# Attention output with tokens on partitions, and the attention tasks placed one projection block later

## The edit

`o` comes with tokens on partitions: `qe` and `scT` are loaded and the state and the values move, 256 wide. ScalarE makes the squares with their sums (`sq`) and the scaling (`sc`), GpSimd adds epsilon and takes the root, and TensorE turns the eight scaled blocks back (`tn`, two tasks of four). VectorE multiplies these from PSUM into the gates; the norm's weights go into the product for the output gate. `S` of a chunk moves behind `lv` 0 of the next. An accumulating task waits for the score that it uses and no longer for all scores made so far. The tasks are spread evenly over slots 4 to 22 (before: from 3 on, two in a slot at first), and slot 23 has `sq`, `sc`, `tn`, `tn` of the last chunk.

```diff
--- before.py
+++ after.py
@@ -151,8 +151,8 @@
         S = view(SB, D, "p (h v) -> p h v", h=H)
         qe = [view(QE + 512 * i, 512, "p (h t) -> p h t", h=H) for i in range(2)]
         kd = view(KD, 512, "p (h t) -> p h t", h=H)
-        o_t = view(OT, D, "p (b t) -> p b t", b=8)
-        o_sq = view(OSQ, D, "p (b t) -> p b t", b=8)
+        o_raw = view(OT, D)
+        o_n = view(OSQ, D)
         conv_sum = view(OT + 512, 512)
         sq_sum = view(KD, 512)
         diag4 = view(RST, 512, "p (h t) -> p h t", h=H)
@@ -344,31 +344,27 @@
             return wslot[m % NSLOTS]
 
 
-        tasks = [("kdm", 0), ("Sm", 0)]
+        tasks = [("kdm", 0)]
         for c in range(NT):
             body = [("lv", c, i) for i in range(7)] + [("diag", c)]
             if c:
-                body.insert(2, ("ss", c - 1))
-                body.insert(5, ("bc", c - 1))
-            if c < NT - 1:
-                body.append(("kd", c))
-            body.append(("o", c))
-            if c < NT - 1:
-                body.append(("S", c))
-            tasks += body
-        tasks += [("ss", NT - 1), ("bc", NT - 1)]
+                body[1:4] = [("sq", c - 1), ("lv", c, 1), ("sc", c - 1), ("lv", c, 2), ("tn", c - 1, 0), ("lv", c, 3), ("tn", c - 1, 1)]
+            body.insert(1, ("S", c - 1) if c else ("Sm", 0))
+            tasks += body + ([("kd", c)] if c < NT - 1 else []) + [("o", c)]
+        last_tasks = [("sq", NT - 1), ("sc", NT - 1), ("tn", NT - 1, 0), ("tn", NT - 1, 1)]
         e_tasks = [t for t in tasks if t[0] in ("kdm", "lv", "kd")]
-        s_tasks = [t for t in tasks if t[0] in ("kdm", "lv", "diag", "kd", "ss", "bc")]
+        SCORES = ("kdm", "lv", "diag", "kd", "tn")
+        s_tasks = [t for t in tasks + last_tasks if t[0] in SCORES]
         a_tasks = [t for t in tasks if t[0] in ("Sm", "o", "S")]
 
-        NSLOT = 24
+        NSLOT, FIRST_SLOT = 24, 4
         slots = [[] for _ in range(NSLOT)]
-        left = list(tasks)
-        for b in range(3, NSLOT):
-            n = 2 if b < 13 else -(-len(left) // (NSLOT - b))
-            for _ in range(min(n, len(left))):
-                slots[b].append(left.pop(0))
-        assert not left
+        on_pe = len([t for t in tasks if t[0] not in ("sq", "sc")])
+        n = 0
+        for t in tasks:
+            slots[FIRST_SLOT + n * (NSLOT - 1 - FIRST_SLOT) // on_pe].append(t)
+            n += t[0] not in ("sq", "sc")
+        slots[NSLOT - 1] = last_tasks
         GA_BLOCKS, OG_BLOCKS = range(0, 8), range(8, 16)
 
 
@@ -658,7 +654,9 @@
 
             def attend(t):
                 kind, c = t[0], t[1]
-                if kind in ("kdm", "lv", "diag", "kd", "ss", "bc"):
+                if kind in ("sq", "sc"):
+                    return
+                if kind in SCORES:
                     s = n_s[0]
                     n_s[0] += 1
                     bank = 4 + s % 2
@@ -682,30 +680,25 @@
                     for h in range(H):
                         m = pe.matmul(PS[:, bank, P * h:P * h + P], Kf[:, h, P * c:P * c + P], Qf[:, h, P * c:P * c + P],
                                       start=True, stop=True)
-                elif kind == "ss":
-                    pe.wait_ge(sem("o_sq"), c + 1)
-
-                    for j in range(8):
-                        m = pe.matmul(PS[:, bank, j // 2:j // 2 + 1], o_sq[:, j, :], ones[:, 0:1], start=(j % 2 == 0), stop=(j % 2 == 1))
-                elif kind == "bc":
-                    pe.wait_ge(sem("o_diag"), c + 1)
-                    m = pe.matmul(PS[:, bank, :], ones, view(RST, 512), start=True, stop=True)
-                if kind in ("kdm", "lv", "diag", "kd", "ss", "bc"):
+                elif kind == "tn":
+                    pe.wait_ge(sem("o_scaled"), c + 1)
+                    for h in range(H):
+                        m = pe.transpose(PS[:, bank, P * h:P * h + P], o_n[:, 512 * t[2] + P * h:512 * t[2] + P * h + P], ident)
+                if kind in SCORES:
                     m.then_inc(sem("score_done"), 1)
                     return
                 a = n_a[0]
                 n_a[0] += 1
                 if a >= 1:
                     pe.wait_ge(sem("acc_taken"), a)
-                pe.wait_ge(sem("score_taken"), n_s[0])
+                made_by = {"Sm": ("kdm", c), "S": ("kd", c), "o": ("diag", c)}[kind]
+                pe.wait_ge(sem("score_taken"), s_tasks.index(made_by) + 1)
                 if kind == "o":
                     pe.wait_ge(sem("qe_ready"), c + 1)
                     for h in range(H):
-                        for vb in range(2):
-                            j = 2 * h + vb
-                            o = PS[:, 6 + j // 4, P * (j % 4):P * (j % 4) + P]
-                            pe.matmul(o, S[:, h, P * vb:P * vb + P], qe[c % 2][:, h, :], start=True, stop=False)
-                            m = pe.matmul(o, V[:, c, P * j:P * j + P], scT[c % 2][:, h, :], start=False, stop=True)
+                        o = PS[:, 6 + h // 2, DV * (h % 2):DV * (h % 2) + DV]
+                        pe.matmul(o, qe[c % 2][:, h, :], S[:, h, :], start=True, stop=False)
+                        m = pe.matmul(o, scT[c % 2][:, h, :], V[:, c, DV * h:DV * h + DV], start=False, stop=True)
                 else:
                     rows = META if kind == "Sm" else P
                     vs = Vm if kind == "Sm" else V[:, c, :]
@@ -726,7 +719,7 @@
                 proj512(w, b % 4, hnT)
                 if b == 0:
                     meta_values(1)
-                if b == 3:
+                if b == FIRST_SLOT:
                     pe.wait_ge(sem("vm_taken"), 2)
 
                     pe.wait_ge(sem("ln_scaled"), 8)
@@ -1054,6 +1047,21 @@
                             ev = ev[:, :, 0:META]
                         act.activation(ev, ev, ACT.Exp, scale=-1.0 / TAU).then_inc(sem("e_exp"), 1)
                         n_e += 1
+                    if t[0] == "sq":
+                        c = t[1]
+                        act.wait_ge(sem("acc_taken"), a_tasks.index(("o", c)) + 1)
+                        if c:
+                            act.wait_ge(sem("score_done"), s_tasks.index(("tn", c - 1, 1)) + 1)
+                        for h in range(H):
+                            m = act.activation(o_n[:, DV * h:DV * h + DV], o_raw[:, DV * h:DV * h + DV], ACT.Square, scale=float(DV) ** -0.5,
+                                               accum_out=ss[:, h:h + 1])
+                        m.then_inc(sem("o_sq"), 1)
+                    if t[0] == "sc":
+                        c = t[1]
+                        act.wait_ge(sem("o_rstd"), c + 1)
+                        for h in range(H):
+                            m = act.activation(o_n[:, DV * h:DV * h + DV], o_raw[:, DV * h:DV * h + DV], ACT.Copy, scale=rs[:, h:h + 1])
+                        m.then_inc(sem("o_scaled"), 1)
                     if t[0] == "lv" and t[2] == 0:
                         c = t[1]
                         if c >= 2:
@@ -1223,13 +1231,10 @@
                     if t[0] == "lv" and t[2] == 0:
                         pool.wait_ge(sem("qe_exp"), c + 1)
                         pool.tensor_tensor(qe[c % 2], qe[c % 2], Qf[:, :, P * c:P * c + P], ALU.mult).then_inc(sem("qe_ready"), 1)
-                    if t[0] == "o":
-                        pool.wait_ge(sem("acc_taken"), a_tasks.index(t) + 1)
-                        if c >= 1:
-                            pool.wait_ge(sem("score_done"), s_tasks.index(("ss", c - 1)) + 1)
-                        pool.tensor_tensor(o_sq, o_t, o_t, ALU.mult).then_inc(sem("o_sq"), 1)
-                    if t[0] == "ss":
-                        rsqrt(rs[:, 0:H], "score_taken", s_tasks.index(t) + 1, "o_rstd")
+                    if t[0] == "sq":
+                        pool.wait_ge(sem("o_sq"), c + 1)
+                        link(pool.tensor_scalar(rs[:, 0:H], ss[:, 0:H], EPS, None, ALU.add))
+                        pool.tensor_tensor(rs[:, 0:H], rs[:, 0:H], nhalf.to_broadcast([P, H]), ALU.pow).then_inc(sem("o_rstd"), 1)
                 if b in GA_BLOCKS:
                     pool.wait_ge(sem("sgl_act"), 14 + b + 1)
                     pool.tensor_scalar(GT[:, b, :], GT[:, b, :], 1.0, None, ALU.add).then_inc(sem("ga_ready"), 1)
@@ -1458,21 +1465,12 @@
                             dve.wait_ge(sem("acc_done"), a_tasks.index(("o", c - 2)) + 1)
                         dve.copy_predicated(scT[c % 2], mk, bank).then_inc(sem("score_taken"), 1)
                         dve.wait_ge(sem("score_taken"), s + 1)
-                    elif kind == "ss":
-                        dve.tensor_scalar(rs[:, 0:H], PS[:, 4 + s % 2, 0:H], 1.0 / DV, EPS, ALU.mult, ALU.add).then_inc(sem("score_taken"), 1)
-                        diagonals("o_rstd", c + 1, "o_diag")
-                    elif kind == "bc":
-                        o4 = o_t.rearrange("p (h b) t -> p h b t", h=H)
-                        r4 = PS[:, 4 + s % 2, :].rearrange("p (h o t) -> p h o t", h=H, o=1).broadcast_to([P, H, 2, P])
```

(19 more changed lines are left out.)

## The program it belongs to

```python
    b = jnp.cumsum(ai, axis=2)
    ...
    o = (jnp.einsum('bhts,bhsv->bhtv', scores, vi)
         + jnp.einsum('bhtd,bhdv->bhtv', qi * jnp.exp(b), S))
    ...
    S = jnp.exp(b_last[:, :, 0, :])[..., None] * S + jnp.einsum('bhsd,bhsv->bhdv', k_dec, vi)
...
o = o * lax.rsqrt(jnp.mean(o * o, axis=-1, keepdims=True) + EPS)
o = o.transpose(0, 2, 1, 3).reshape(B, L, V_W) * gla_norm_g[i].astype(jnp.float32)
branch_a = o.astype(h.dtype) * jax.nn.silu(og)
...
g_a, g_b = jnp.split(jax.nn.sigmoid(gates + b_gate[i]), 2, axis=-1)
h = h + (g_a * branch_a + g_b * branch_b) @ w_out[i]
```

## Baseline

| What | Value |
|---|---|
| time, median of 3 | 1635.76 us (1635.27 to 1637.58) |
| the profiled execution | 1636.13 us, its span 1634.4 us |
| busy: TensorE / VectorE / ScalarE / GpSimd | 87% / 31% / 11% / 19% of the span |
| DMA, mean over the span | 286 GB/s |
| TensorE on a projection block (L620, 16 records) | 6.87 us |
| TensorE on an `o` task (L707, L708) | about 3.6 us (from 346.4 to 350.0 us) |
| VectorE L1488, copy of 128x1024 from PSUM | 1.22 us each |
| ScalarE L1119, 128x256 from PSUM | 383 ns each |
| GpSimd L1172, inverse root on 128x4 | 1.02 us each |
| TensorE waits over 2 us before the experts, at slots | 1 of 2.1 us (L674), 1 of 3.3 us (L680), 1 of 2.2 us (L692) |

### Its profile

The page is one execution under the profiler, slowest core; times in us unless marked ns, Lnnn a source line. Parts: engine busy times, 40 slices in busy tenths (PEclk is TensorE's granted clock), DMA queues, the critical chain, the costliest instruction groups (busy, mean ns, idle before and its releaser), DMA issues.

```text
span 1634.4 us, 18487 instructions
## 1 busy us (share of the span) xinstructions
PE 1426.1 (87%) x7942; PEld 825.7 (51%) x7942; DVE 510.5 (31%) x906; ACT 178.5 (11%) x328; POOL 310.8 (19%) x260
## 2 busy tenths in 40 slices
PE   8999999999989999999987887887787787787786
PEld 7887544455555446655444444444444444444442
DVE  2789993545543215511111111111111111111114
ACT  3003212211110002000000000000000000000001
POOL 2587203433430000111110010010010010001000
PEclk9999999899999999999999999999999999999999
DMA  6214121111112644999999999999999999999974
GB/s 216 86 70 155 58 97 52 52 52 53 52 52 65 252 167 178 383 419 425 424 424 425 424 424 425 425 425 425 424 426 424 426 424 425 426 425 425 424 317 182
DMA packets 72449, 467.97 MB, mean 286 GB/s; under 512 B 15004, under 2 KB 23512, under 8 KB 48303
## 3 DMA queue, kind: packets, MB, share of 16 engines
q1 hardware_dynamic: 62351, 456.38, 68.0%
q0 software_dynamic: 10000, 10.40, 1.8%
q10 hardware_dynamic: 16, 0.00, 0.0%
HBM read 466.33 MB, written 24.64 MB: 300 GB/s over the span
## 4 chain that ended last, share of the span: by engine, by line
PE 46%; DMA 46%; POOL 3%; DVE 3%; issue 1%; ACT 0%; POOLq 0%; DVEq 0%; ACTq 0%
DMA arena<-w_ed 20%; PE PS L620 15%; DMA arena<-w_eg 15%; DMA arena<-w_eu 12%; PE PS L842 7%; PE PS L554 6%; PE PS L749 3%; PE PS L637 3%; PE PS L857 3%; POOL arena L1181 2%; PE PS L680 2%; PE PS L530 1%; PE PS L713 1%; PE PS L707 0%; PE PS L938 0%
## 5 line engine op out<-in xcount | busy, mean ns | idle before, releaser
L842 PE MATMUL PS<-arena 128*64 128x256 f32 x4096 | 499.6, 395 | 100.7 <-DMA arena<-w_eg 79.9
L842 PEld LDWEIGHTS PS<-arena 128*64 128x64 f32 x4096 | 305.2, 136 | 296.5 <-issue 133.5
L857 PE MATMUL PS<-arena 128*64 128x512 f32 x1024 | 233.2, 596 | 62.6 <-DMA arena<-w_ed 62.6
L620 PE MATMUL PS<-arena 128*128 128x512 f32 x576 | 256.4, 602 | 0.7 <-ACT arena L985 0.7
L1772 DVE COPY arena<-PS 128x256 f32<-128x256 f32 x64 | 27.1, 424 | 536.7 <-PE PS L851 536.5
L1258 POOL DMA_INDIRECT y_rows<-arena,to_rows x62 | 61.9, 999 | 679.1 <-ACT arena L1112 670.4
L620 PEld LDWEIGHTS PS<-arena 128*128 128x128 f32 x576 | 109.7, 193 | 133.3 <-issue 131.3
L857 PEld LDWEIGHTS PS<-arena 128*64 128x64 f32 x1024 | 79.3, 136 | 188.2 <-issue 185.1
L1384 DVE SCALAR_TENSOR_TENSOR arena<-arena 128x512 f32<-128x512 f32 x240 | 169.0, 779 | 0.0
L554 PE MATMUL PS<-arena 128*128 128x264 f32 x608 | 136.0, 386 | 1.2 <-ACTq L1001 1.2
L554 PEld LDWEIGHTS PS<-arena 128*128 128x128 f32 x608 | 115.3, 190 | 21.6 <-ACTq L1001 1.7
(11 more groups left out here) (231 smaller groups left out, 918.3 us busy)
## 6 DMA issues: line engine op xcount, KB each, us to landing
arena<-w_eg SPq DMA_DIRECT2D x64, 2048.0 KB, 47.5
arena<-w_eu SPq DMA_DIRECT2D x64, 2048.0 KB, 46.8
arena<-w_ed SPq DMA_DIRECT2D x64, 2048.0 KB, 47.0
arena<-w_in SPq DMA_DIRECT2D x10, 2048.0 KB, 7.8
arena<-w_in SPq DMA_DIRECT2D x8, 1024.0 KB, 9.4
y_rows<-arena SPq DMA_DIRECT2D x8, 512.0 KB, 11.8
arena<-w_pw SPq DMA_DIRECT2D x2, 2048.0 KB, 8.3
arena<-w_out SPq DMA_DIRECT2D x2, 2048.0 KB, 17.2
```

The source lines that it names most:

```text
L620: t = pe.matmul(PS[:, b, :], w[:, k, P * c:P * c + P], moving[:, k, 0:T], start=(k == 0), stop=(k == KT - 1))
L842: t = pe.matmul(PS[CAP * g:CAP * g + CAP, bank, 256 * a:256 * a + 256], xv[:, k, col0:col0 + CAP], w[:, k, g], start=(k == 0), stop=(k == ...
L857: t = pe.matmul(PS[CAP * g:CAP * g + CAP, 6 + e, :], hT[e][:, j % 2, j // 2, :], w[:, j, 512 * g:512 * g + 512], start=(j == 0), stop=(j = ...
```

## Timing with the edit

New time over old: 0.9822, so faster.

| | before | after |
|---|---|---|
| time, median of 4 | 1635.59 us (1635.27 to 1637.58) | 1608.05 us (1606.10 to 1633.35) |
| ratio after to before | | 0.9822, 95% interval 0.9805 to 0.9839 |
| first gate block to end of the pointwise projection | 310.1 us (263.79 to 573.86) | 281.5 us (290.35 to 571.81) |
| from there to the end of the span | 1060.5 us | 1059.8 us |

A forecast was written before the change was run, and what follows sets the result against it. The prediction took TensorE to bound the kernel where the change acts, so only its work and waits count. The terms 6 + 8 + 5 + 4.5 + 2.5 - 1 gave 25 us of gain: 1611 us, range 1603 to 1624.

The forecast's parts named there:

- TensorE bounds the stage, and the gain reaches the end: TensorE is busy almost throughout 310 to 472 us, so only it counts; gains precede the experts and should reach the end.
- Less TensorE work: Sums of squares and spreading go, some 10 us; 32 block transposes come, about 4 us: net gain 6 us.
- The first slot with attention tasks: At 290 to 310 us, starting one block later saves 2.9 us idle and 5.2 us of clock: 8 us.
- The stall of 3.3 us late in the attention: At 472 to 482 us, 3.3 us idle and 1.7 us clock go, GpSimd having less before its products: 5 us.
- The tail: At 511 to 522 us, the last block covers the norm, 2.2 us idle and 3.4 us clock: 4.5 us counted.
- TensorE's waits ahead of the output product: At the output product, four waits of 3.8 us in all shrink to one: gain 2.5 us.
- The state product waits more: The state product, now behind one score task, waits about 0.4 us three times: -1 us.
- The way to slower: ScalarE's squares and scaling delay the next scores' exponentials; four chunks cost 40 us, about 1650 us; slower by over 0.2%: 0.03.

## Afterwards

### Why the prediction was right, and where three of its steps were not

1611 us was forecast, 1608.05 us measured: a gain of 25 us forecast, 27.5 us measured. The main cause of the gain is that TensorE, which bounds the attention stage, lost nearly all its waits there (13.9 us became 2.2 us) and the low clock behind them (10.3 us), 21 to 22 of the 28.6 us by which the stage got shorter; the rest, some 7 us, is less TensorE work.

- **TensorE bounds the stage, and the gain reaches the end.** Right. The stage got shorter by 28.6 us, and what follows it took 1060.5 us before and 1059.8 after.
- **Less TensorE work, 6 us forecast.** Right: counted directly, the products that summed the squares (6.9 us) and those that spread the inverse root (3.4 us at full clock) went, and eight tasks of turning blocks back (0.44 us each) came, 6.8 us net. With the waits and the lost clock taken off, 28.6 - 11.7 - 10.3 = 6.6 us are left; this is good to 1 us only, as an estimate from the traces, since TensorE was idle for about 2 us in all while the clock stood at half.
- **The first slot with attention tasks, where the inputs come late, 8 us forecast.** Right: with only the first three tasks put back one block earlier the stage took 8.3 us more (the kernel 7.4 us), 3.4 us of them idle and the rest lost to a granted clock of 0.72 and 0.77 in two stretches of 10 us. A level between is a mean of the two, 1.2 and 2.4 GHz: a full-rate stretch of TensorE had gone before the wait, and it worked at the lower one for a time after it. The Trainium skill, *TensorE: Matmul & The Clock Gate*, section "What's actually happening", says that the throttled state is the default and activity releases it; the trace agrees in that the clock was low behind the wait and back at 1.00 in a stretch of full work. So a wait of a few us on TensorE costs more than its length.
- **The stall of 3.3 us late in the attention, 5 us forecast.** The size was right, the reason was wrong. I had put it down to GpSimd having too much ahead of its products. With the squares taken off GpSimd and given to ScalarE, in the new placement with the old layout, the wait of 3.3 us stayed to the tenth. It is GpSimd's inverse root waiting for TensorE's sums, with the next products in order behind it. The new layout removes it because the sums no longer come from TensorE: with the layout alone in the old slots there was no such wait. That the size came right is luck in part: it was read off the old wait, and less load on GpSimd alone would not have brought it.
- **The tail, the last chunk's norm, which now runs under the last gate block, 4.5 us forecast.** Undersized by 1.1 us. I allowed some 1 us for a chain as long as the block. The chain took 6.4 us, the block takes 6.87, and no wait is left, so all of 2.2 us idle and 3.4 us of clock came back. With the last output product moved behind the block, so that the chain lay open, the stage took 7.0 us more.
- **TensorE's waits ahead of the output product, 2.5 us forecast.** Right, 2.9 us: 3.8 us in four have become 0.9 in one. It is the placement that did it: the same 0.9 us came with the placement alone, and the 3.8 us stayed with the layout alone.
- **The state product waits more, -1 us forecast.** Half right: it does wait 0.4 us three times, as forecast, but the kernel before waited there 1.3 us at once, which I had not set against it. Net nothing.
- **The way to slower: squares and scaling hold back the exponentials.** It did not come. The last chunk's chain takes its 6.4 us under a projection block, and TensorE's score products waited for nothing.

What the sum hid, with the change taken as two halves, the layout of the output and the placement of the tasks: its terms were written as if each stood by itself. The first slot and the output's waits, some 11 us, are gains of the placement, and other waits ate most of them when it was made alone. With the new placement and the old layout the kernel took 1660.16 us against 1662.73 us, with 4.3 us of new waits for GpSimd and 2.6 us at the state product; with the new layout in the old slots it took 1620.19 us against 1636.5 us.

### What to carry to other kernels

Where engines go through one list in order, look at a wait for the round trip that ends in it, and not for the busiest engine: a task that goes out from TensorE over two engines and back must not stand ahead of work that TensorE needs in the same slot. Give every such chain a block of TensorE work that is at least as long, the last one too (here 6.4 us under 6.87 us), and start when the inputs are there, as a wait of 3 us can cost 8 us with the clock. Before the parts of a change are priced one by one, ask whether one part only pays once the other has cleared its way.

### What the runs showed of the hardware that was not expected

One GpSimd addition of 128x528 took 1.6 us in one traced execution and 34.7 us in another, at a place up to which the two kernels do the same. GpSimd and VectorE in the kernel before and in the kernel after, around 154 us (start, length, engine, line):

```profile
146.93 14.84 DVE L1384 SCALAR_TENSOR_TENSOR arena<-arena 128x512 f32<-128x512 f32 x16
...
154.58 1.61 POOL L1187 TENSOR_TENSOR arena<-arena 128x528 f32<-128x528 f32 x1 [4.12 <-ACT arena L1004]
```

```profile
153.94 34.72 POOL L1195 TENSOR_TENSOR arena<-arena 128x528 f32<-128x528 f32 x1 [4.12 <-ACT arena L997]
```

```profile
182.79 4.71 DVE L1389 SCALAR_TENSOR_TENSOR arena<-arena 128x512 f32<-128x512 f32 x7
187.43 2.95 DVE L1392 TENSOR_SCALAR arena<-arena 128x512 f32<-128x512 f32 x2
```

In the kernel after VectorE runs the convolution's taps back to back from 146 to 187.5 us, and the long addition ends at 188.7 us, 1.2 us behind the last tap, which is about what such an addition takes by itself (1.3 us). Two earlier ones, in both kernels (30.6 and 36.1 us), end in the same way, 1.2 us behind the last tap, at 93 and 141 us of the kernel after. The Trainium skill, *GPSIMD Engine Reference*, section "1. Specifications", says that GpSimd shares its SBUF interfaces with VectorE and contends with VectorE's instructions that have two SBUF inputs; the taps are such instructions, and the trace agrees with that. Why the addition gets in between the taps in one execution and in another not was not tested. Where the additions do get in VectorE's taps are slower: in the kernel before 60 of them took 49.5 us from 146 us on, and 39.8 us in the group before, while one long addition stood open. The long addition is worth some 26 us: 1635.59 and 1662.73 us for the kernel before, 1608.05 and 1633.09 us for the kernel after, as much as the change itself.

The lost clock does not follow the idle time. In the kernel before 2.2 us of idle time at the tail came with 3.4 us of lost clock; with the last norm uncovered 6.4 us of idle time were followed by 1.4 us of it, as the low clock had set in while TensorE was still idle (0.71 over that stretch, 0.86 over the 10 us behind it); and three waits of 1.4 us, with the placement alone, left the granted clock at 1.00.
